# FFN of a decoder step: block products in another order, with three added onto one PSUM bank

## The edit

The seven products are reordered. From the second step of an FFN on, products 0, 2, 4 and 6 all go onto bank 0: after products 0, 2 and 4, and again after 6, the running sum is copied or added out (ACT after 0, 2 and 6; DVE adds it to a block after 4), and the next product continues the accumulation. That leaves three block adds on DVE in a step where there were five, and four ACT copies where there were three. Product 6 now waits for the second block add, the one of product 4. The first step of an FFN keeps five block adds, begins products 0, 1, 3, 5 and 6 with the first three of four k tiles before the last activation tile is there (before: products 0 to 3), and takes its weight operands in the order 0, 2, 4, 5, 1, 3. The rows of `h7` are regrouped: two are made from the even tile of a pair (before: one), and the last group has three (before: four). Sums, slots and semaphore counts follow.

```diff
-        BANK = (0, 1, 2, 3, 0, 1, 2)
-        ROW = (0, 1, 3, 5, 4, 6, 2)
-        READY = (1, 1, 2, 3, 4, 5, 6)
+        SLOT = (0, 0, 1, 2, 3, 4, 5)
+        ORDER_0 = (0, 2, 4, 5, 1, 3)
+        SUM = (1, 0, 2, 3)
+        BANK = (0, 1, 0, 2, 0, 2, 0)
+        ROW = (0, 2, 4, 1, 5, 3, 6)
+        ROW_IN = (1, 1, 2, 2, 3, 3, 3)
+        DONE_0 = (1, 3, 5, 2, 7, 4, 6)
+        SLOT_FREE = ((3, 5, 2, 7, 4, 6), (2, 3, 4, 5, 6, 7))
...
+            s1, s2, s3, s4 = (s_sum[:, b, :].rearrange("p (k c) -> p k c", c=P) for b in range(4))
+            for b, (out, one, two, op) in list(enumerate(((s1, a21, a22, ALU.add), (s2, s1, a11, ALU.subtract),
+                                                          (s3, a11, a21, ALU.subtract), (s4, a12, s2, ALU.subtract))))[first:last]:
...
+            def hi(a, b):
+                act.activation(h7_hi[:, i, a:b, :], st[:, a + (a > 0):b + (a > 0), :], ACT.Copy).then_inc(h7_hi_ok, 1)
+
             act.wait_ge(h_in_ok, KD * fi + m + 1)
             if n == 0:
-                act.activation(h7_hi[:, i, 0, :], st[:, 0, :], ACT.Copy).then_inc(h7_hi_ok, 1)
-                squared()
+                act.wait_ge(h_sum_ok, 16 * fi + 4 * i + 1)
+                hi(0, 2)
             else:
-                act.activation(h7_hi[:, i, 1:3, :], st[:, 2:4, :], ACT.Copy).then_inc(h7_hi_ok, 1)
+                hi(2, 4)
                 act.wait_ge(h_sum_ok, 16 * fi + 4 * i + 4)
-                act.activation(h7_hi[:, i, 3:7, :], st[:, 4:8, :], ACT.Copy).then_inc(h7_hi_ok, 1)
-                squared()
+                hi(4, 7)
+            squared()
...
             if n == 0:
-                dve.tensor_tensor(st[:, 4, :], st[:, 1, :], st[:, 0, :], ALU.subtract).then_inc(h_sum_ok, 1)
-                lo(1, 0, 1)
+                dve.tensor_tensor(st[:, 1, :], st[:, 2, :], st[:, 0, :], ALU.subtract).then_inc(h_sum_ok, 1)
+                lo(1, 0, 2)
...
-                dve.tensor_tensor(st[:, 7, :], st[:, 2, :], st[:, 5, :], ALU.subtract).then_inc(h_sum_ok, 1)
-                lo(2, 1, 3)
-                lo(3, 3, 7)
+                dve.tensor_tensor(st[:, 7, :], st[:, 3, :], st[:, 5, :], ALU.subtract).then_inc(h_sum_ok, 1)
+                lo(2, 2, 4)
+                lo(3, 4, 7)
...
-                ahead(0, 1, 2, 3)
+                ahead(0, 2, 4, 5)
                 mixed_act(act, fi, KD - 1)
-                ahead(0, 4, 5)
+                ahead(0, 1, 3)
...
-                    kept(st, 1, 0)
+                    kept(st, 0, 0)
                     if behind:
                         down_hi_act(act, fi, behind.n)
                     if s == 1:
                         silu(st)
-                    ahead(u + 1, 0)
+                    if s:
+                        ahead(u + 1, 0)
                     if final:
                         down_hi_act(act, fi, KEPT_DOWNS)
+                    kept(st, 2, 1)
+                    if s:
+                        ahead(u + 1, 1)
+                    else:
+                        ahead(u + 1, 0)
                     kept(st, 3, 3)
-                    ahead(u + 1, 1, 2)
-                    kept(st, 5, 1)
-                    ahead(u + 1, 3, 4)
-                    if s == 0:
+                    if s:
+                        ahead(u + 1, 2, 3, 4)
+                    else:
+                        ahead(u + 1, 1, 2)
                         stat_act(act, up, 1)
+                        kept(st, 4, 2)
+                        ahead(u + 1, 3, 4)
+                    if s:
+                        kept(st, 6, 2)
                     ahead(u + 1, 5)
...
-            def block(st, p, n, bank, other):
+            def block(st, p, n, bank):
                 dve.wait_ge(part_mm, up_mm(fi, st.n, p))
-                dve.tensor_tensor(block_of(st, n), bank_of(bank), block_of(st, other), ALU.add).then_inc(block_ok, 1)
+                dve.tensor_tensor(block_of(st, n), bank, block_of(st, n), ALU.add).then_inc(block_ok, 1)
...
-                dve.wait_ge(block_ok, block_at(fi, st.n) + 5)
+                dve.wait_ge(kept_ok, kept_at(fi, st.n) + 4)
+                dve.wait_ge(block_ok, block_at(fi, st.n + 1))
...
-                    block(st, 2, 0, 1, 0)
+                    block(st, 1, 0, bank_of(1))
                     ahead(u + 1, 0)
                     if final:
                         down_lo_dve(dve, fi, KEPT_DOWNS)
                     sums(u + 1, 2, 4)
                     ahead(u + 1, 1, 2)
                     dve.wait_ge(kept_ok, kept_at(fi, u) + 3)
-                    block(st, 5, 2, 3, 1)
-                    dve.wait_ge(block_ok, block_at(fi, u) + 2)
-                    dve.tensor_tensor(block_of(st, 3), block_of(st, 2), block_of(st, 3), ALU.add).then_inc(block_ok, 1)
-                    ahead(u + 1, 3)
-                    block(st, 6, 2, 1, 2)
-                    ahead(u + 1, 4)
-                    block(st, 7, 1, 2, 1)
+                    if s:
+                        block(st, 4, 3, bank_of(0))
+                        ahead(u + 1, 3)
+                        block(st, 5, 1, bank_of(2))
+                        ahead(u + 1, 4)
+                    else:
+                        block(st, 3, 1, bank_of(2))
+                        dve.wait_ge(block_ok, block_at(fi, u) + 2)
+                        block(st, 5, 1, first_bank(5))
+                        dve.wait_ge(kept_ok, kept_at(fi, u) + 4)
+                        dve.tensor_tensor(block_of(st, 3), block_of(st, 2), block_of(st, 3), ALU.add).then_inc(block_ok, 1)
+                        block(st, 6, 2, first_bank(6))
+                        ahead(u + 1, 3, 4)
                     whole_block(st)
...
-            def product(s, p, ks, start=True, stop=True):
-                out = bank_of(BANK[p])
-                r = (0, 0, 1, 2, 3, 4, 5)[p]
-                w = [slot_of(hi, wx, r) for hi, wx in ((w_hi, wx_hi), (w_lo, wx_lo))]
+            def product(s, p, ks):
+                out = bank_of(BANK[p]) if s else first_bank(p)
+                opens = p in ((0, 1, 3) if s else (0, 1, 3, 5, 6))
+                closes = p in ((1, 5, 6) if s else (1, 3, 4, 5, 6))
+                w = [slot_of(hi, wx, SLOT[p]) for hi, wx in ((w_hi, wx_hi), (w_lo, wx_lo))]
                 at_k = [(2 * k + p if p < 2 else k) * P for k in range(KD // 2)]
                 for k in ks:
                     if s == 0:
-                        pe.wait_ge(h7_lo_ok, 12 * fi + 3 * k + (1, 2, 2, 3, 3, 3, 3)[ROW[p]])
+                        pe.wait_ge(h7_lo_ok, 12 * fi + 3 * k + ROW_IN[ROW[p]])
                     for n, (a, h) in enumerate(((w[0], h7_hi), (w[0], h7_lo), (w[1], h7_hi))):
                         ins = pe.matmul(out, a[:, at_k[k]:at_k[k] + P], h[:, k, ROW[p], :],
-                                        start=start and p < 4 and k == 0 and n == 0 or start and p == 5 and k == 0 and n == 0,
-                                        stop=k == KD // 2 - 1 and n == 2 and p not in (0, 2), skip_group_check=p in (0, 2, 4, 6))
+                                        start=opens and k == 0 and n == 0, stop=closes and k == KD // 2 - 1 and n == 2,
+                                        skip_group_check=not (opens and closes))
                 return ins
 
             def weights_ready(u, p):
...
             def bank_free(u, p):
                 if p == 0:
-                    pe.wait_ge(kept_ok, kept_at(fi, u - 1) + 3)
-                elif p < 4:
-                    pe.wait_ge(block_ok, block_at(fi, u - 1) + (4, 5, 2)[p - 1])
+                    pe.wait_ge(kept_ok, kept_at(fi, u - 1) + 4)
+                elif p in (1, 3):
+                    pe.wait_ge(block_ok, block_at(fi, u - 1) + (1, 3 if u > 1 else 2)[p // 2])
...
-                    for p in range(4):
-                        weights_ready(st.n, p)
-                        product(s, p, range(KD // 2 - 1))
-                    for p in range(4):
-                        product(s, p, range(KD // 2 - 1, KD // 2)).then_inc(part_mm, 1)
-                for p in range(4 if s == 0 else 0, 7):
+                    pe.wait_ge(evac, up["tile"] - 1)
+                    early, late = range(KD // 2 - 1), range(KD // 2 - 1, KD // 2)
+                    for p in (0, 1, 3, 5, 6):
+                        weights_ready(0, p)
+                        product(s, p, early)
+                    for p in (0, 3, 1, 5):
+                        product(s, p, late).then_inc(part_mm, 1)
+                    weights_ready(0, 2)
+                    pe.wait_ge(kept_ok, kept_at(fi, 0) + 1)
+                    product(s, 2, range(KD // 2)).then_inc(part_mm, 1)
+                    product(s, 6, late).then_inc(part_mm, 1)
+                    weights_ready(0, 4)
+                    pe.wait_ge(evac, up["tile"])
+                    stat_pe(pe, up, 1)
+                    pe.wait_ge(kept_ok, kept_at(fi, 0) + 2)
+                    product(s, 4, range(KD // 2)).then_inc(part_mm, 1)
+                    continue
+                for p in range(7):
```

(109 more changed lines are left out.)

## The computation

```python
D_MODEL, D_FF, SEQ, DEC_BATCH, DEPTH = 1024, 2816, 512, 8, 2
...
def swiglu(h, wg, wu, wd):
    return (jax.nn.silu(h @ wg) * (h @ wu)) @ wd
...
xp = xp + 0.5 * swiglu(rmsnorm(xp, norm_ffn1[i]), ffn1_wg[i], ffn1_wu[i], ffn1_wd[i])
# mixer: attention in layer 0, convolution module in layer 1
xp = xp + 0.5 * swiglu(rmsnorm(xp, norm_ffn2[i]), ffn2_wg[i], ffn2_wu[i], ffn2_wd[i])
# then the per-layer input embedding; xs (8 sample rows) goes the same way
```

## The kernel as it stood

| | |
|---|---|
| median of 3 runs | 2212.25 us (2211.87 to 2215.16) |
| the profiled execution's own time | 2214.66 us |
| its span in the profile | 2212.9 us |
| granted PE clock, mean share of full speed | 0.982 |
| PE busy | 2086.8 us (94%) |
| DVE busy | 1735.4 us (78%) |
| ACT busy | 1034.8 us (47%) |

### One profiled run, no edit

How to read it: one execution, slowest core, us unless ns; L and a number is a source line. 1 busy time by engine, 2 the same in 40 slices (tenths; PEclk the granted TensorE clock), 3 DMA queues, 4 the chain that set the end, 5 groups by cost and what they waited for, 6 DMA issues and landing times. The chain is left out here.

```text
span 2212.9 us, 41837 instructions
## 1 busy us (share of the span) xinstructions
PE 2086.8 (94%) x16909; PEld 1983.3 (90%) x16909; DVE 1735.4 (78%) x2521; ACT 1034.8 (47%) x1620; POOL 174.6 (8%) x169
## 2 busy tenths in 40 slices
PE   5999999979998999999997999999998889999998
PEld 4999999967776999999997999999765789999998
DVE  7998887468885798888679988886545799888864
ACT  5544444446664654444455444444212565444443
POOL 2000001110000200000114100001123100000020
PEclk9999999989999999999998999999999899999999
DMA  3433332435664433333233433322664133333312
GB/s 106 114 111 96 106 96 68 154 105 191 228 210 126 119 111 105 97 105 96 67 96 111 134 110 106 96 87 69 186 158 130 51 104 116 96 106 96 105 51 84
DMA packets 334258, 249.10 MB, mean 113 GB/s; under 512 B 8762, under 2 KB 317658, under 8 KB 334072
## 3 DMA queue, kind: packets, MB, share of 16 engines
q1 hardware_dynamic: 321400, 227.44, 33.9%
q0 software_dynamic: 3968, 14.79, 2.6%
q10 hardware_dynamic: 8704, 4.26, 0.7%
HBM read 232.92 MB, written 13.53 MB: 111 GB/s over the span
## 5 line engine op out<-in xcount | busy, mean ns | idle before, releaser
L816 PE MATMUL ps<-h_hi,w_hi 128*128 128x260 f32 x1408 | 403.0, 286 | 32.2 <-issue 11.4
L816 PE MATMUL ps<-h_lo,w_hi 128*128 128x260 f32 x1408 | 401.7, 285 | 0.0
L816 PE MATMUL ps<-h_hi,w_lo 128*128 128x260 f32 x1408 | 401.0, 285 | 0.0
L816 PE MATMUL ps<-h_hi,wx_hi 128*128 128x260 f32 x1056 | 301.4, 285 | 8.4 <-DVE wx_lo L612 5.3
L816 PE MATMUL ps<-h_hi,wx_lo 128*128 128x260 f32 x1056 | 300.7, 285 | 0.0
L816 PEld LDWEIGHTS ps<-h_hi,w_hi 128*128 128x128 f32 x1408 | 268.5, 191 | 35.5 <-issue 21.3
L816 PE MATMUL ps<-h_lo,wx_hi 128*128 128x260 f32 x1056 | 300.2, 284 | 0.0
L816 PEld LDWEIGHTS ps<-h_hi,w_lo 128*128 128x128 f32 x1408 | 269.0, 191 | 0.0
L816 PEld LDWEIGHTS ps<-h_lo,w_hi 128*128 128x128 f32 x1408 | 268.1, 190 | 0.1
L641 ACT ACTIVATE s_all<-ps 128x260 f32<-128x260 f32 x264 | 101.5, 385 | 295.5 <-PE ps L816 294.9
L836 PE MATMUL ps<-a_hi,wd_hi 128*128 128x260 f32 x1152 | 231.2, 282 | 0.0
(11 more groups left out here) (281 smaller groups left out, 4527.1 us busy)
## 6 DMA issues: line engine op xcount, KB each, us to landing
w_raw<-in_ffn_wg SPq DMA_DIRECT2D x88, 512.0 KB, 4.8
w_raw<-in_ffn_wu SPq DMA_DIRECT2D x88, 512.0 KB, 4.7
square<-in_ffn_wd SPq DMA_DIRECT2D x64, 512.0 KB, 3.5
kc<-in_cache_k SPq DMA_DIRECT2D x32, 512.0 KB, 5.4
vc<-in_cache_v SPq DMA_DIRECT2D x28, 512.0 KB, 5.9
w_raw<-in_attn_w_qkv SPq DMA_DIRECT2D x24, 512.0 KB, 5.2
g<-g_rows POOLq DMA_DIRECT2D x32, 268.0 KB, 5.3
w_raw<-in_ffn_wd SPq DMA_DIRECT2D x16, 512.0 KB, 4.9
```

What stands on the lines that cost most here:

```text
L816: ins = pe.matmul(out, a[:, at_k[k]:at_k[k] + P], h[:, k, ROW[p], :], start=start and p < 4 and k == 0 and n == 0 or start and p == 5 and ...
```

## Timing with the edit

The kernel now needs 1.5% more time.

The changed kernel takes 2246.72 us (2246.25 to 2249.42, 5 runs) against 2212.32 us before: a ratio of 1.0152 on record, with a 95% interval of 1.014 to 1.0163 (the two medians alone give 1.0155). It is 34 us slower, and the time lies outside the predicted range. The profiled execution of after has a span of 2244.6 us, 31.7 more than before, at a granted clock of 0.979.

A forecast was written before the change was run, and what follows sets the result against it. The prediction took PE to bound the later FFN steps and DVE's instruction order the start of each FFN. It summed 2212.25 + 4.8 (product 6 later) - 1 (banks and early products) = 2216 us, range 2206 to 2224.

The forecast's parts named there:

- the wait: Step 2 of each FFN: product 6 waits for the add after product 4, 1.2 us later, 4.8 over four FFNs.
- The step that failed: Later FFN steps: the second add ends 0.25 us before product 6 is due, so no stall was expected.
- The term that was mis-sized: FFN start, DVE without a gap: two adds fewer in step 1, 0.42 us each, save about 0.8 us.
- The term with the wrong sign: FFN starts: banks free sooner and five products begun early take back about 1 us in all.
- a gain of a few tenths: Start of an FFN: the smaller last group of h gives a few tenths of a us more.
- The rival: FFN starts: step 2 begins sooner, some 2 of PE's 4.4 idle us return each time, 2204 us; chance of faster 0.25.

## Review

### Why the prediction was wrong

**The main cause.** The change makes product 6 of a step wait for the DVE add after product 4, because both use the same bank, and the add stands behind two weight sums and two splits in DVE's order. With product 6 on a bank of its own (and the sum of products 0, 2 and 4 left out of the block) the kernel took 2226.65 us instead of 2246.72, and with the same results and only the two sums moved behind the add it took 2227.5 us. So 19 to 20 of the 34 us are this wait. The granted clock is not what gave them back: in FFN 1, where it was at its full level in all three traces, the stretch from the last low part of h to the last down matmul took 349.0 us before, 354.9 after and 349.3 with product 6 on its own bank. The prediction named the wait and forecast a longer time, but gave it 4.8 us, 1.2 us at the start of each FFN and nothing in the later steps. Measured, the first down matmul came 3.0 to 4.4 us later behind the last low part of h, and the rest of each FFN took 2 to 3 us more. By estimate, at most 6.4 us of the whole loss are a lower clock, mostly at the starts.

**The step that failed.** The prediction said that the later steps would not stall, since the add would end 0.25 us before product 6 is due. It read that margin from one step that follows a down product of 48 matmuls. Steps 4 and 6 follow one of 24, with 2.86 us where the other has 5.74, and there DVE has not caught up. The trace before had it, on PE and on DVE:

```profile
1835.78 10.10 PE ps L816 x84
```

```profile
1845.88 0.42 DVE L726 TENSOR_TENSOR s_all<-ps,s_all 128x260 f32<-128x260 f32 x1
```

In step 4 of FFN 3, begun at 1835.78, the add at the same place in DVE's order began 10.1 us in, where product 6 is due after 8.66. After the change product 6 was late by 0.8 us in step 4 and 1.3 us in step 6 of that FFN, by the chain of waits, and the stretch from the first down matmul to the end of each FFN grew by 2 to 3 us. In the steps behind 48 matmuls the forecast held nearly: 10.08 to 10.18 us for 84 matmuls, 10.10 before.

**The term that was mis-sized.** The prediction took DVE to run without a gap at the start of an FFN, though its own row has it busy for 13.5 of 15 us there, and took 0.8 us off for two adds fewer in a step. DVE did get 61.9 us less to do in all. But the scaling of the block, DVE's next large instruction, now waits for ACT's copy after product 6, and in just the steps in which product 6 waits for DVE's add, DVE stood idle for 0.74 us there (steps 1, 2 and 4 of FFN 1). What the adds had saved came back as a wait of two engines for each other. With product 6 on its own bank, and with the two sums moved, this idle time in those steps is gone.

**The term with the wrong sign.** Banks that come free sooner and five products begun early were to bring back 1 us. Products 0, 2, 4 and 6 share a bank, and an ACT copy stands between them; before, the next product on that bank came three or four products later. At the start of step 1 PE waited 3.1 us in three FFNs and 1.8 us in the fourth for a copy that stood behind the table load and the statistics on ACT. With that copy put first the wait was 0.57 us, but 1.39 and 0.49 us came up at the next two products on the bank, which wait for copies in the same way, and the kernel took 2243.35 us, 3.4 less. The load on ACT took 1.28 us in these rows. The Trainium skill (ScalarE: Activation LUTs, What ACT_TABLE_LOAD costs) gives about 1283 ns for it, which the trace agrees with, and 1380 ns of drain besides, which this trace does not show: the load began 0.02 us after the split ahead of it ended, and Ln 0.02 us after the load.

**What is left.** With the copy first, product 6 on its own bank and one more split moved on ACT, the kernel still took 2221.59 us, 10 over before. The regrouping of h, alone on the kernel before, took 2216.65 us, 5 over: the high part of the even tile waits for DVE's subtraction, and DVE waits 0.77 us for it. The prediction had this as a gain of a few tenths, from the shorter last group. The other 5 are not located. The waits for copies on bank 0 that remain (0.57, 1.39 and 0.48 us in step 1 and its border, by the profile) are not their place by the trace of that kernel with three edits: in FFN 0 and 1, with the clock at its full level, it took 349.2 us from the last low part of h to the last down matmul, 0.2 us more than before.

**What held.** A longer time was forecast and came, though the forecast was close to even (chances of 0.38 for slower and 0.37 for same); product 6 and its add were named, and PE stays the limit of the later steps, 1831 matmuls in 220 us for 1836. The rival, that DVE's saved work lets the second step begin sooner and takes the kernel to 2204 us, fell: DVE was busy 61.9 us less and the kernel took 34 us more, and with the same work in another order 19 us came back.

### What to carry to other kernels

Accumulating several products on one bank, with reads in between, saves adds but puts each reader's engine between two products: compare the time from a product's end to its read, in the reader's order, with the time until the next product on that bank, and do it in the step where the reader lags most, not in a steady one. Where two engines come to wait for each other within a step, as PE and DVE did here, instructions saved on one of them can turn into idle time. And an instruction order that frees the waiting engine first is worth trying before the algebra is changed: two sums moved were worth 19 us here, though the kernel stayed 0.7% slower than before the change.

### What the runs showed of the hardware

- Where the next product on a half bank follows directly, the copy between the two cost PE 0.57 us where ACT had nothing else to do first (between steps 1 and 2 of each FFN): ACT's copy took 0.37 to 0.40 us, and the next product began about 0.14 us after the copy or add that released it. The Trainium skill (PSUM — Partial Sum Buffer, The four PSUM rules) says that a synchronised read of a partial sum in the middle of an accumulation group is allowed, which the changed kernel agrees with; it says nothing of the wait.
- The profile named the wrong releaser where two events ended within 0.02 us (a split at 777.50, the copy at 777.48); the program's own waits settled it.
- The granted clock fell to its half level (1.2 GHz) at the starts of FFNs, in FFN 3 of the changed kernel twice for 3.4 us: at 1816.29 us, 1.2 us after the end of a wait of PE of 1.99 us, and at 1823.12, 0.2 us after the end of one of 1.83 us. The 12 matmuls of product 0 of step 1, which begin at 1822.94, took 2.79 us in such a stretch; at the full level 84 matmuls took 10.08 us, which is 1.44 for 12.
